# Hybrid SSD and mixture-of-experts layer: VectorE's w_out halves ahead of the group sums, the last two w_out blocks complete ahead of the router, and another order of the dt product

## The diff under test

Four things are changed. (1) The dt product has weights and activations exchanged: 8 products of 256 columns that give dt transposed, then a copy by VectorE and two transposes after the first `w_in` block; the decay matmuls follow the third block and not the second. (2) VectorE makes its half of block `LAST + 3` ahead of the group sums, its half of `LAST + 5` ahead of the first group's additions, and `square_sums` stands one product later. (3) The last two `w_out` blocks are complete before the router's transposes, and both token tiles' transposes and logits follow as one sequence. (4) Each bias is written once, without repeats.

(`dtT` is a buffer that the kernel before declares already.)

```diff
--- before.py
+++ after.py
@@ -300,6 +300,7 @@
         xT_dve = sem("xT_dve")
         xT_act = sem("xT_act")
         dt_ps = sem("dt_ps")
+        dtT_ready = sem("dtT_ready")
         dtx_ready = sem("dtx_ready")
         dt_exp = sem("dt_exp")
         adt_ready = sem("adt_ready")
@@ -987,12 +988,14 @@
                 dve.tensor_tensor(xg[:, n // 2, 1, 2 * (n % 2):2 * (n % 2) + 2, :], xnT[:, part_, :], xg[:, n // 2, 0, 2 * (n % 2):2 * (n % 2) + 2, :].bitcast(F32),
                                   ALU.subtract).then_inc(xlo_ready, 1)
             split_lo(0)
+            dve.wait_ge(dt_ps, 1)
+            dve.tensor_copy(dtT[0:HEADS, :], ps[0:HEADS, 3, 0:T]).then_inc(dtT_ready, 1)
             split_lo(1)
 
-            dve.wait_ge(dt_ps, 1)
+            dve.wait_ge(dt_ps, 2)
             dve.wait_ge(dt_rows_loaded, 32)
             chain.step(dve.tensor_tensor(dt_y.rearrange("p (c e) -> p c e", c=TT),
-                                         ps[:, 2:4, 0:HEADS],
+                                         ps[:, 2, 0:TT * HEADS].rearrange("p (c e) -> p c e", c=TT),
                                          spread(dtb_row, 1, TT), ALU.add))
             chain.step(dve.tensor_scalar(dt_x, dt_y, -1.0, None, ALU.mult))
             sent(dve.tensor_tensor(dt_x, dt_x, dt_y, ALU.max), dtx_ready, 1)
@@ -1045,7 +1048,7 @@
                 if b > 0:
                     conv_silu(b - 1)
                 conv_block(b)
-                if b == 1:
+                if b == 2:
 
                     dve.wait_ge(acum_ps, 1)
                     chain.step(dve.tensor_copy(small[:, acum_at:acum_at + 3 * HEADS], ps[:, 5, 0:3 * HEADS]))
@@ -1162,13 +1165,13 @@
                                                in1=xg[:, n // 4, 0, n % 4, :].bitcast(F32), op0=ALU.mult, op1=ALU.subtract)
                 if n % 2:
                     ins.then_inc(g_lo_ready, 1)
+            split_lo(LAST + 3)
             for g in range(GROUPS):
                 dve.wait_ge(g_squared, g + 1)
                 chain.step(dve.tensor_tensor(sq_ssd[:, 4 * g:4 * g + 2, :], sq_ssd[:, 4 * g:4 * g + 2, :],
                                              sq_ssd[:, 4 * g + 2:4 * g + 4, :], ALU.add))
                 dve.tensor_tensor(sq_ssd[:, 4 * g, :], sq_ssd[:, 4 * g, :], sq_ssd[:, 4 * g + 1, :], ALU.add)\
                     .then_inc(g_summed, 1)
-            split_lo(LAST + 3)
 
             def add_group(g, bank0, quarters=range(4)):
 
@@ -1187,9 +1190,9 @@
                 .then_inc(ms_ready, 1)
             dve.tensor_scalar(mix_ms[:, TT:3 * TT], ps[:, 4, TT:3 * TT], 1.0 / 512, EPS, ALU.mult, ALU.add)\
                 .then_inc(ms_ready, 1)
+            split_lo(LAST + 5)
             dve.wait_ge(mix_rstd_ready, 1)
             add_group(0, 0)
-            split_lo(LAST + 5)
             split_lo(LAST + 6)
             add_group(1, 4)
             split_lo(LAST + 7)
@@ -1203,13 +1206,11 @@
                                 ps[:, 4 + 2 * n + m, :].rearrange("p (k j) -> p k j", k=4))\
                     .then_inc(hT_dve, 1)
 
-            add_group(2, 0, range(3))
+            add_group(2, 0)
             copy_hT(0, 0)
             copy_hT(0, 1)
             copy_hT(1, 0)
             for n, t in enumerate((1, 0)):
-                if n == 1:
-                    add_group(2, 0, (3,))
                 dve.wait_ge(rstd2_ready, n + 1)
                 dve.wait_ge(logit_ps, n + 1)
                 chain.step(dve.scalar_tensor_tensor(out=logit[:, t, :], in0=ps[:, 4 + 2 * n, 0:E],
@@ -1398,9 +1399,8 @@
                     pe.wait_ge(xT_dve, k // 2 + 1)
                 elif k == 6:
                     pe.wait_ge(xT_act, 2)
-                for t in range(TT):
-                    mm = pe.matmul(ps[:, 2 + t, 0:HEADS], xnT[:, k, t * P:t * P + P], wdt[:, k, :],
-                                   start=(k == 0), stop=(k == KD - 1))
+                mm = pe.matmul(ps[0:HEADS, 3, 0:T], wdt[:, k, :], xnT[:, k, :],
+                               start=(k == 0), stop=(k == KD - 1))
             mm.then_inc(dt_ps, 1)
 
             def w_in_block(b, bank):
@@ -1425,8 +1425,17 @@
             for b in range(A_BLOCKS):
                 if b >= 4:
                     pe.wait_ge(conv_sum, b - 3)
+                elif b == 2:
+                    pe.wait_ge(dtx_ready, 1)
                 w_in_block(b, b % 4)
-                if b == 1:
+                if b == 0:
+
+                    pe.wait_ge(dtT_ready, 1)
+                    for t in range(TT):
+                        mm = pe.transpose(ps[:, 2, t * HEADS:t * HEADS + HEADS],
+                                          dtT[0:HEADS, t * P:t * P + P], ident[0:HEADS, 0:HEADS])
+                    mm.then_inc(dt_ps, 1)
+                if b == 2:
 
                     pe.wait_ge(adt_ready, 1)
                     pe.matmul(ps[:, 5, 0:TT * HEADS], upto[:, :], adt, start=True, stop=True)
@@ -1580,7 +1589,7 @@
                     final = n == len(blocks) - 1
                     wait_parts(LAST + i)
                     for r in range(4):
-                        if (i, r) == (3, 2):
+                        if (i, r) == (3, 3):
                             square_sums()
                         t, half = divmod(3 - r, 2)
                         mm = out_products(LAST + i, src, tile0 + 2 * n, t, half, bank0 + 3 - r,
@@ -1607,19 +1616,15 @@
                 mm = out_products(last[n], xg_part, 4 + 2 * n, t, half, 3 - r, n == 0, n == 1)
                 if n == 1:
                     mm.then_inc(mix_ps, 1)
-                if (n, r) == (0, 3):
-                    hT_half(0, 0)
-                    hT_half(0, 1)
-                    hT_half(1, 0)
-                    logits(0, (0, 1)).then_inc(logit_ps, 1)
-                    logits(1, (0,))
-
+
+            hT_half(0, 0)
+            hT_half(0, 1)
+            hT_half(1, 0)
+            hT_half(1, 1)
+            logits(0, (0, 1)).then_inc(logit_ps, 1)
+            logits(1, (0, 1)).then_inc(logit_ps, 1)
             pe.wait_ge(bias_parts_ready, len(BIAS_PIECES))
-            bias(0, (2,) * 3)
-            hT_half(1, 1)
-            bias(0, (3,) * 3, None)
-            logits(1, (1,)).then_inc(logit_ps, 1)
-            bias(0, (0,) * 6)
+            bias(0, (2, 3, 0), None)
 
             pe.wait_ge(mask_ready, 2)
             pe.matmul(ps[:, 6, 0:TT * E], before[:, :], masks, start=True, stop=False)
@@ -1780,11 +1785,9 @@
                 if not isinstance(rnd, int):
                     pe.wait_ge(moe_added, rnd * 4)
                     bias(g0, range(4))
-                if isinstance(rnd, int):
-                    bias(g0, (1,) * 3, None)
                 gather(g0, 0)
                 if isinstance(rnd, int):
-                    bias(g0, (1,) * 4, 1)
+                    bias(g0, (1,), 1)
                     for u in range(2):
                         item(u + 1, u, u, 0, u, cold=(u == 0))
                 else:
```

## What the kernel has to compute

```python
def mixer_block(xn, ...):
    proj = xn @ w_in
    z, xbc, dt_raw, g_b, g_c, u = jnp.split(proj, PROJ_SPLITS, axis=-1)
    xbc = jax.nn.silu(causal_depthwise_conv(xbc, ssd_conv_w) + ssd_conv_b)
    dt = jax.nn.softplus(dt_raw + dt_bias)
    y = ssd_chunked_scan(xs_h * dt_h[..., None], dt_h * a, bs, cs)
    y_ssd = gated_group_rms_norm(y + d_skip * xs_h, z, ssd_norm_w, N_GROUPS)
    y_sc = rms_norm(g_b * causal_depthwise_conv(g_c * u, sc_conv_w), sc_norm_w)
    return jnp.concatenate([y_ssd, y_sc], axis=-1) @ w_out
...
logits = xf @ w_router + b_router
top_logit, top_idx = lax.top_k(logits, TOP_K)
gates = jax.nn.softmax(top_logit, axis=-1)
...
gu = xb @ w_gate_up[e] + b_gate_up[e]
hid = (up + 1.0) * (gate * jax.nn.sigmoid(SWIGLU_ALPHA * gate))
out = hid @ w_down[e] + b_down[e]
```

## The kernel as it stood

| | |
|---|---|
| median of 3 runs | 1162.36 us (1161.06 to 1162.97) |
| the profiled execution | 1161.15 us, span 1159.4 us |
| TensorE matmuls busy | 1080.4 us, 93% |
| VectorE, ScalarE, GpSimd busy | 352.6, 202.5, 55.2 us |
| DMA | 441.50 MB, mean 381 GB/s |
| chain that ended last | PE 61%, DMA 34% |

### Profiler output for the unedited kernel

How to read it: one execution, slowest core, us unless ns; L and a number is a source line. 1 busy time by engine, 2 the same in 40 slices (tenths; PEclk the granted TensorE clock), 3 DMA queues, 4 the chain that set the end, 5 groups by cost and what they waited for, 6 DMA issues and landing times.

```text
span 1159.4 us, 13609 instructions
## 1 busy us (share of the span) xinstructions
PE 1080.4 (93%) x5496; PEld 544.5 (47%) x5496; DVE 352.6 (30%) x554; ACT 202.5 (17%) x290; POOL 55.2 (5%) x61
## 2 busy tenths in 40 slices
PE   8999998999999989898989898989898989898986
PEld 7999987634434333433343333333333333333432
DVE  5988885313212121212121212121212121211212
ACT  5646454301010000000000000001000101010102
POOL 1001056100000000000000000000000000000000
PEclk8999999799999999999999999999999999999999
DMA  9755589679999999999999999999999999999994
GB/s 272 276 182 167 179 324 347 252 274 370 429 428 426 428 427 431 427 428 431 427 428 429 427 431 427 429 430 427 429 428 427 431 427 429 429 427 429 428 418 177
DMA packets 60065, 441.50 MB, mean 381 GB/s; under 512 B 6528, under 2 KB 29180, under 8 KB 35132
## 3 DMA queue, kind: packets, MB, share of 16 engines
q1 hardware_dynamic: 57980, 436.87, 91.5%
q0 software_dynamic: 464, 3.69, 0.8%
q10 hardware_dynamic: 1584, 0.43, 0.2%
HBM read 439.90 MB, written 1.06 MB: 380 GB/s over the span
## 4 chain that ended last, share of the span: by engine, by line
PE 61%; DMA 34%; DVE 1%; ACT 1%; issue 1%; POOL 1%; SPq 1%; ACTq 0%; DVEq 0%; POOLq 0%
PE ps L1654 35%; DMA ring<-in_w_gate_up 34%; PE ps L1639 6%; PE ps L1414 4%; PE ps L1415 4%; PE ps L1420 4%; PE ps L1732 2%; PE ps L1554 1%; PE ps L1558 1%; PE ps L1555 1%; PE ps L1511 1%; PE ps L1770 1%; PE ps L1726 1%; ACT whi L744 1%; POOL wlo L636 0%
## 5 line engine op out<-in xcount | busy, mean ns | idle before, releaser
L1654 PE MATMUL ps<-ring,work 128*64 128x512 f32 x3040 | 693.7, 608 | 59.0 <-DMA ring<-in_w_gate_up 54.8
L1654 PEld LDWEIGHTS ps<-ring,work 128*64 128x64 f32 x3040 | 226.2, 140 | 499.2 <-issue 480.5
L1313 DVE TENSOR_SCALAR work<-ps 128x512 f32<-128x512 f32 x32 | 22.1, 692 | 435.0 <-PE ps L1654 434.4
L906 ACT ACTIVATE work<-work 128x512 f32<-128x512 f32 x32 | 20.2, 631 | 538.6 <-DVE work L1313 537.1
L1338 DVE TENSOR_TENSOR work<-work,ps 128x512 f32<-128x512 f32 x60 | 41.3, 688 | 223.5 <-PE ps L1770 223.5
L1414 PE MATMUL ps<-xg,whi 128*128 128x256 f32 x352 | 88.5, 288 | 0.4 <-ACT whi L744 0.4
L1415 PE MATMUL ps<-xg,whi 128*128 128x256 f32 x352 | 87.7, 286 | 0.0
L744 ACT ACTIVATE whi<-work 128x1024 fp32r<-128x1024 f32 x60 | 60.1, 1051 | 64.2 <-PE ps L1420 47.5
L1639 PEld LDWEIGHTS ps<-work 128*128 128x128 f32 x512 | 63.8, 199 | 14.4 <-issue 14.4
L1414 PEld LDWEIGHTS ps<-xg,whi 128*128 128x128 f32 x352 | 68.6, 195 | 0.9 <-issue 0.9
L1415 PEld LDWEIGHTS ps<-xg,whi 128*128 128x128 f32 x352 | 68.7, 195 | 0.2 <-issue 0.2
(11 more groups left out here) (211 smaller groups left out, 630.9 us busy)
## 6 DMA issues: line engine op xcount, KB each, us to landing
ring<-in_w_gate_up SPq DMA_DIRECT2D x123, 2048.0 KB, 26.5
ring<-in_w_down SPq DMA_DIRECT2D x59, 2048.0 KB, 26.8
work<-in_w_in SPq DMA_DIRECT2D x22, 1024.0 KB, 5.6
work<-in_w_out SPq DMA_DIRECT2D x8, 1024.0 KB, 5.0
ring<-in_w_down SPq DMA_DIRECT2D x8, 1024.0 KB, 7.0
ring<-in_w_gate_up SPq DMA_DIRECT2D x6, 1024.0 KB, 24.8
ring<-acum_scratch POOLq DMA_DIRECT2D x1, 2048.0 KB, 10.1
work<-in_w_gate_up SPq DMA_DIRECT2D x1, 2048.0 KB, 12.9
```

The source lines that it names most:

```text
L1654: mm = pe.matmul(ps[a * 64:a * 64 + 64, bank, :], lhs[:, a * 64:a * 64 + 64], w[a], start=first, stop=last, skip_group_check=True)
```

## Timing with the edit

The kernel now needs 0.88% less time.

The changed kernel takes 1152.1 us (median of 4 runs, 1150.55 to 1152.31) against 1161.89 us for the kernel before in the same comparison: 9.8 us less, a ratio of 0.9912 with a 95% interval of 0.9895 to 0.9929. The profiled execution took 1152.31 us with a span of 1150.5 us.

The account below looks back on a forecast made before the run. The prediction took the expert stage as bound by loads from 387 us on, its end moving with TensorE's start. Savings of 4.2 + 3.2 + 0.8 + 0.4 = 8.6 us gave 1153.8 us, range 1149.5 to 1159.5 us.

Parts of the forecast that it names:

- the end moves with TensorE's start: Expert stage: loads wait for buffers TensorE frees, so the end should move with the first pair's start, then 227.65 us.
- All passed on to the end: From the first pair's start to the kernel's end: the whole 8.6 us saved ahead of it should reach the end.
- The w_out stage: Block LAST + 3: 2.3 us idle gap and 1.9 us of low clock behind it should go, together 4.2 us.
- The router: Third product pair's end to second tile's top-4 step: 12.6 us should become 9.4, 3.2 us less.
- the repeats behind the gather: Repeated bias matmuls ending ahead of the first expert matmul: writing each bias once should save another 0.8 us.
- The dt product: At the start, wider dt matmuls may keep the clock up for the first block: 0 to 1.6 us, put at 0.4.
- The later start of VectorE's dt chain: At the start, VectorE's dt chain begins 4 us later, which the two-block lead of the halves should absorb.
- The strongest way to the other side: First expert pairs: without repeated biases, low clock some 20 us longer, costing 10 us, giving 1163.8 us; chance of slower 0.06.

## Looking back

### Why the prediction was right, and where its sum was not

The forecast was 1153.8 us, 8.6 us less; measured were 1152.1 us, 9.8 us less. The range held, but two errors stood against each other: TensorE's start gained 2.4 us more than the sum had, and 1.5 us of the gain were lost on the way to the end.

**The main cause.** The time falls because TensorE comes to the first expert matmul 11.0 us earlier (216.63 us instead of 227.65), and the largest piece of that is one call: VectorE's half of the fourth w_out block made ahead of the group sums. With this call moved alone, the way from the first w_out block to the first expert matmul takes 64.26 us instead of 70.63, 6.4 us less (one run); with the whole new order of the w_out stage, and nothing else, it takes 63.44 us, and the kernel 1156.16 us instead of 1162.07. The other pieces, by single parts and by difference: the dt product 1.1 us, the rest of the w_out order 0.8 us, the router's order with the repeats dropped 2.7 us on top of the new w_out order. 6.4 + 1.1 + 0.8 + 2.7 = 11.0 us.

**That the end moves with TensorE's start** was right. The expert stage is bound by loads from 376 us on, but each load waits for a buffer that TensorE frees: with the expert stage held back by twelve bias matmuls, every earlier load left as it was, the first expert matmul came 4.9 us later and the last products 4.4 us later.

**"All passed on to the end"** is the step that failed. The first expert matmul gained 11.0 us, the third pair 11.6, and the last matmuls ended only 9.5 us earlier. TensorE came to the wait ahead of the last 64 expert matmuls 12.7 us earlier (1119.74 us for 1132.42), but stood there for 2.12 us instead of 0.38; so they started 10.9 us earlier. While it stood, the granted clock fell to 0.50, at 1121.4 us, and stayed there for the first 3.0 us of these matmuls, which took 15.41 us in all instead of 13.95: another 1.5 us lost. In the five kernels with such a wait of 1.5 us or more they took 15.4 to 15.7 us, and in the three with 0.4 us they took 13.95. That this wait is for one of the last loads was not tested: the profile names nothing for it, ScalarE's last copy ahead of it was done by 1120.4 us, and the DMA engines moved 381 to 393 GB/s from then until TensorE went on. Nor is it the price of a large gain: with the dt product alone changed, TensorE's start was only 1.0 us earlier, and the wait was 2.21 us and the matmuls 15.65 us. The prediction looked at the loads in the middle of the stage and not at their last ones.

**The w_out stage** was put at 4.2 us and gave 4.43: 2.3 us of idle time and the low clock behind it went, as forecast. 3.84 us of it come with the one call (36.33 us for 40.17), 0.6 us with the square sums one product later and the half of the sixth block ahead of the additions. GpSimd's half of the same block grew from 2.95 to 4.09 us beside VectorE's, which takes 1.22; it was done at 173.38 us, 0.1 us ahead of TensorE's start on the block. The Trainium skill, page "SBUF — State Buffer", section "Who interferes with whom", states that only the port pair shared by VectorE and GpSimd causes contention and that it is an exclusive lock; the trace agrees, as the 1.14 us more are about one of VectorE's instructions.

**The router** was put at 3.2 us for the order and 0.8 us for the repeats behind the gather, together 4.0, and took 5.45 us less (25.01 us for 30.46). From the third product pair to the second tile's top-4 step the count was good: 12.3 us before (218.47 us less 206.14), 8.8 us after, 3.5 us less for a forecast of 3.2. (The prediction's 12.6 us begin 0.2 us too early.) But 1.4 us of the 3.5 come with the new w_out order alone: that step stands 21.3 us behind ScalarE's copy of the last block in the kernel before, 19.9 us with only the w_out order changed, and 17.8 us in the changed kernel. What was left out are the repeats further ahead: those ahead of the masks and ahead of the gather outlasted their waits too, by 0.4 and 0.8 us.

**That part of the router's gain comes from the w_out stage** was missed. The sum treated stage and router as separate terms, each priced in the kernel before. But the kernel before ran 12.1 us of its router at the lower clock (3.4 us from 212 us on, 8.7 us from 219 us on), and most of that goes as soon as the gap in the w_out stage goes: with the one call moved, the clock was low for 5.3 us, from 216.2 us on, and the router's unchanged code took 27.93 us instead of 30.46. Alone, the w_out order gave 7.2 us and the router 5.5; together they gave 9.9, not 12.7. The overlap fits a spell of the low clock that either part removes: with the router's order changed and the gap left in place, the clock fell only at 215.0 us and was low for 6.4 us of the router. Why the clock holds longer without the gap is not settled: in two runs with the gap and the old router it fell 15 us behind ScalarE's copy of the last block, in two without the gap 23 us behind it, and no run tried what in between decides.

**The dt product** was put at 0.4 us and gave 1.1: alone, it kept the granted clock at 1.00 from 14 to 20 us, where it was 0.50, and shortened the way to the w_out stage from 140.95 to 139.81 us. This way scatters by 1.0 us among the four kernels with the old product (140.29 to 141.30 us) and by 0.05 us among the four with the new one, so the gain is known only as 0.5 to 1.5 us. In its own run it did not reach the end: the last matmuls ended 0.8 us later than before, for the wait and the low clock told above. The later start of VectorE's dt chain cost nothing that shows up to the w_out stage, as forecast.

**The strongest way to the other side**, a clock that stays low without the repeats of the bias matmuls, did not come about. In the changed kernel the clock is low from 210.0 to 220.2 us, 3.6 us into the expert matmuls; in the kernel before it was low until 232.6 us, 5.0 us into them. With repeats put back it fell while TensorE was busy without a gap, at 209.4 us, stayed low to 223 us, and the way to the first expert matmul was 2.2 us longer, since nine repeats took 4.21 us and outlasted the wait that they were to fill.

### What to carry to other kernels

Where one engine makes an operand that the bottleneck engine waits for and also does bookkeeping needed later, look at the order of the two first: one call moved gave 6.4 of 11.0 us here, and 2.5 of them in a stage that the call does not touch. Price each part in the kernel that has the others too, since terms that include the clock do not add. Filler matmuls have to be measured: if the clock falls anyway, they run twice as long as planned and end behind the wait that they fill; and where loads bound the end, look at what TensorE finds at the last of them: here a wait of 2.1 us and 3.0 us of matmuls at the lower clock.

### What the hardware showed that was not expected

- TensorE was busy without a gap, and the granted clock stayed low. With the start held back by twelve more bias matmuls it worked without a gap from 213.7 us on (gather, 13 bias matmuls in 5.84 us, then the experts), and the granted clock was 0.50 until 224.9 us, 3.4 us into the expert matmuls. In this stretch the profile has:

```profile
214.00:220.00 6.00, 6.00 (x18) 4.86 (x18) 1.57 (x8) 0.00 (x0) 0.00 (x0) 0.50 0.94 380
220.00:224.00 4.00, 4.00 (x10) 1.42 (x10) 0.00 (x0) 0.00 (x0) 0.00 (x0) 0.50 0.02 8
224.00:226.00 2.00, 2.00 (x10) 0.66 (x8) 0.00 (x0) 0.00 (x0) 0.00 (x0) 0.78 0.00 0
```

  The Trainium skill, page "TensorE: Matmul & The Clock Gate", section "What's actually happening", has two levels, 1.2 and 2.4 GHz, and says that "the default state is throttled, and activity releases the throttle". The two levels are in these rows (0.50 and 1.00). The release came during the expert matmuls here, and not during the 5.84 us of bias matmuls ahead of them.

- With the new dt product (16 matmuls of 256 columns in the trace) the clock was at 1.00 from 11 to 25 us, with TensorE busy for 4.13 us of the 4.50 from 11 to 15.5 us. With the old one (32 of 16 columns) TensorE was busy for all of the 4.50 us in the kernel before, and the clock fell to 0.50 at 14.1 us; in the three other kernels with the old one it fell at 14.8, 15.4 and 17.1 us.
